# Hybrid decoder block: the last expert batch's down projection by column quarters, and a final store in three pieces

### What is the reference?

```python
y = jnp.zeros((B * L, D), dtype=F32)
for e in range(N_EXPERTS):
    h = jax.nn.silu(xt @ w_gate[e]) * (xt @ w_up[e])
    y = y + combine[:, e:e + 1] * (h @ w_down[e]).astype(F32)
...
h = h + y
h = rms_norm(h, final_norm_w)
return h[:, N_META:]
```

### What was edited?

The last batch's down weights of all four experts are fetched as 16 pieces of 256 KB, by column quarters (runs of 1 KB). PE runs the last batch quarter by quarter (`last_downs`): 8 down matmuls of 256 columns, then DVE's copy of the quarter, then the combine matmuls for both token tiles with 256 columns each. All four copies are DVE's, none is ACT's. The sums of columns 512 to 767 and 768 to 1023 move to banks 3 and 1, both tiles side by side in a bank, for which the seeds and, in the other batches, the second half's combine are cut into pieces of 256 columns. ACT squares columns 0 to 511, 512 to 767 and 768 to 1023 of each tile, in that order; one Exp serves both tiles. Tile 0 is stored by SP, columns 0 to 767 of tile 1 by ACT's own queue, the last 256 columns of tile 1 by SP. The last batch stands outside the loops of ACT and DVE. Cut to its core (of the last two pieces only the new lines):

```diff
-        last_in, half_sum = sem("last_in"), sem("half_sum")
+        last_in, part_sum = sem("last_in"), sem("part_sum")
+
+        QUARTERS = [slice(k * 256, (k + 1) * 256) for k in range(4)]
+        quarter_in = [None, x_in[0], x_in[1], last_in]
+        quarter_before = [0, 16, 16, 0]
+
+        def sum_of(t, k):
+
+            return bank[2 * t][:, (k % 2) * 256:(k % 2 + 1) * 256] if k < 2 else bank[7 - 2 * k][:, t * 256:(t + 1) * 256]
...
+            def down_signal(e):
+                return (twin_in if NC + e in TWINS else slot_in)[NC + e]
+
             def load_last(first_expert):
 
                 sp.wait_ge(up_used, N_BATCH - 1)
                 load_unit(first_expert, True, NC - 1)
                 sp.dma_start(fnorm_b, final_norm_w.unsqueeze(0).broadcast_to([P, D])).then_inc(h_in, 16)
-                load_unit(first_expert, True, NC)
-                for half in range(2):
-                    cols = slice(half * 512, (half + 1) * 512)
-                    for e in range(1, EPB):
+                for k, cols in enumerate(QUARTERS):
+                    for e in range(EPB):
                         sp.dma_start(down_of(e, True)[:, :, cols],
-                                     w_down_c[:, first_expert + e, :, cols]).then_inc(last_in if half else twin_in[NC + e], 16)
+                                     w_down_c[:, first_expert + e, :, cols]).then_inc(quarter_in[k] if k else down_signal(e), 16)
...
-            for t in range(TT):
-                sp.wait_ge(out_ready, t + 1)
-                if t:
-                    sp.wait_ge(out_a, 1)
-                sp.dma_start(out[0, t * P:(t + 1) * P, :], result[:, t, :]).then_inc(stored, 16)
-            sp.wait_ge(stored, 16 * TT)
+            sp.wait_ge(out_ready, 1)
+            sp.dma_start(out[0, 0:P, :], result[:, 0, :]).then_inc(stored, 16)
+            sp.wait_ge(out_ready, 2)
+            sp.dma_start(out[0, P:2 * P, 768:D], result[:, 1, 768:D]).then_inc(stored, 16)
+            sp.wait_ge(stored, 16 * 3)
...
-                return pe.matmul(bank[2 * t + i // 2][:, (i % 2) * 256:(i % 2 + 1) * 256], ident,
-                                 h_tok[:, t, i * 256:(i + 1) * 256], start=(i % 2 == 0), stop=False, skip_group_check=True)
+                return pe.matmul(sum_of(t, i), ident, h_tok[:, t, i * 256:(i + 1) * 256],
+                                 start=(i == 0 or i >= 2 and t == 1), stop=False, skip_group_check=True)
...
-            def combine_part(b, half, t):
-
-                pe.wait_ge(down_d if half else down_a, b + 1)
-                last = pe.matmul(bank[2 * t + half][:, :], pickT[:, t, :], dsb[:, half * 512:(half + 1) * 512],
-                                 start=False, stop=False, skip_group_check=True)
-                last.then_inc(combined if half and t == TT - 1 else half_sum, 1)
+            def last_downs(b, odd):
+
+                bank_of = (bank[6][:, 0:256], bank[7][:, 0:256], bank[4][:, 0:256], bank[6][:, 256:512])
+                for k, cols in enumerate(QUARTERS):
+                    if k:
+                        pe.wait_ge(quarter_in[k], quarter_before[k] + 16 * EPB)
+                    for fc in range(2):
+                        for e in range(EPB):
+                            last = pe.matmul(bank_of[k][CAP * e:CAP * (e + 1), :], hidT[:, fc, CAP * e:CAP * (e + 1)],
+                                             down_of(e, odd)[:, fc, cols], start=(fc == 0), stop=(fc == 1), tile_position=(0, CAP * e))
+                    last.then_inc(down_used, 1)
+                    pe.wait_ge(down_d, b + k + 1)
+                    for t in range(TT):
+                        last = pe.matmul(sum_of(t, k), pickT[:, t, :], dsb[:, cols],
+                                         start=False, stop=False, skip_group_check=True)
+                        last.then_inc(combined if k == 3 and t == TT - 1 else part_sum, 1)
...
+                if last_one:
+                    last_downs(b, odd)
+                    return
                 for half in range(2):
-                    if last_one and half:
-
-                        combine_part(b, 0, 0)
-                        pe.wait_ge(last_in, 16 * (EPB - 1))
                     for fc in range(2):
                         for e in range(EPB):
                             last = pe.matmul(bank[6 + half][CAP * e:CAP * (e + 1), :], hidT[:, fc, CAP * e:CAP * (e + 1)],
                                              down_of(e, odd)[:, fc, half * 512:(half + 1) * 512], start=(fc == 0), stop=(fc == 1),
                                              tile_position=(0, CAP * e))
                     last.then_inc(down_used, 1)
-                if last_one:
-                    for half, t in ((0, 1), (1, 0), (1, 1)):
-                        combine_part(b, half, t)
-                    return
                 for half in range(2):
                     pe.wait_ge(down_a if half == 0 else down_d, b + 1)
                     for t in range(TT):
-                        last = pe.matmul(bank[2 * t + half][:, :], pickT[:, t, :], dsb[:, half * 512:(half + 1) * 512],
-                                         start=False, stop=False, skip_group_check=True)
+                        for o, cols in [(bank[2 * t][:, :], slice(0, 512))] if half == 0 else [(sum_of(t, k), QUARTERS[k]) for k in (2, 3)]:
+                            last = pe.matmul(o, pickT[:, t, :], dsb[:, cols], start=False, stop=False, skip_group_check=True)
...
+                if last_one:
+                    return
                 act.wait_ge(down_used, 2 * b + 1)
                 act.activation(dsb[:, 0:512], bank[6][:, :], ACT.Copy).then_inc(down_a, 1)
 
             batch(0)
-            with act.Fori(1, N_BATCH) as b:
+            with act.Fori(1, N_BATCH - 1) as b:
                 batch(b)
+            batch(N_BATCH - 1, last_one=True)
...
+            def squares(t, k, src):
+                cols = slice(0, 512) if k == 0 else QUARTERS[k]
+                return act.activation(osq2[:, t, cols], src, ACT.Square, accum_out=sc[:, 8 + k, t:t + 1])
+
+            for k in (0, 2, 3):
+                if k == 3:
+                    act.wait_ge(combined, N_BATCH)
+                else:
+                    act.wait_ge(part_sum, 4 + k)
+                for t in range(TT):
+                    squares(t, k, bank[2 * t][:, :] if k == 0 else sum_of(t, k)).then_inc(ssq3_ready, 1)
+            act.wait_ge(ssq3_ready, 3 * TT)
+            act.wait_ge(var3_ready, 1)
             for t in range(TT):
+                last = act.activation(rstd[:, t:t + 1], sc[:, 11, t:t + 1], ACT.Ln, scale=1.0 / D, bias=ssq[:, t:t + 1])
+            link(last)
+            act.activation(rstd[:, 0:TT], rstd[:, 0:TT], ACT.Exp, scale=-0.5).then_inc(rstd3_ready, 1)
+            act.wait_ge(rstd3_ready, 1)
             act.wait_ge(weighted, 1)
+            act.activation(result[:, 1, 0:768], result[:, 1, 0:768], ACT.Copy, scale=rstd[:, 1:2]).then_inc(out_a, 1)
+            act.wait_ge(out_a, 1)
+            act.dma_start(out[0, P:2 * P, 0:768], result[:, 1, 0:768]).then_inc(stored, 16)
...
+            with dve.Fori(1, N_BATCH - 1) as b:
                 make_pick(b)
                 after_pick(b)
+            last_b = N_BATCH - 1
+            make_pick(last_b)
+            after_pick(last_b, last_one=True)
+            bank_of = (bank[6][:, 0:256], bank[7][:, 0:256], bank[4][:, 0:256], bank[6][:, 256:512])
+            for k, quarter in enumerate(QUARTERS):
+                dve.wait_ge(down_used, 2 * last_b + k + 1)
+                dve.tensor_copy(dsb[:, quarter], bank_of[k]).then_inc(down_d, 1)
...
             dve.wait_ge(h_in, 16 * (TT + 1))
+            dve.wait_ge(ssq3_ready, TT)
+            for t in range(TT):
+                tt(result[:, t, 0:512], bank[2 * t][:, :], fnorm_b[:, 0:512], ALU.mult)
+            dve.wait_ge(ssq3_ready, 2 * TT)
+            link(tt(ssq[:, 0:TT], sc[:, 8, :], sc[:, 10, :], ALU.add))
+            ts(ssq[:, 0:TT], ssq[:, 0:TT], 1.0 / D, EPS, ALU.mult, ALU.add).then_inc(var3_ready, 1)
+            for t in range(TT):
+                last = tt(result[:, t, 512:768], sum_of(t, 2), fnorm_b[:, 512:768], ALU.mult)
+            last.then_inc(weighted, 1)
+            dve.wait_ge(weighted, 1)
             dve.wait_ge(rstd3_ready, 1)
+            for t in range(TT):
+                last = stt(result[:, t, 768:D], sum_of(t, 3), rstd[:, t:t + 1], fnorm_b[:, 768:D], ALU.mult, ALU.mult)
+                if t == 0:
+                    last = ts(result[:, 0, 0:768], result[:, 0, 0:768], rstd[:, 0:1], None, ALU.mult)
+                last.then_inc(out_ready, 1)
```

More of the change, by code:

```diff
@@ L1329, in _ @@
                             pe.wait_ge(f_acc, e * 4 + k + 1)
-                            last = pe.matmul(bank[k][:, :], ident, dsb[:, 0:512], start=False, stop=False, skip_group_check=True)
+                            for o, cols in ([(bank[2 * t][:, :], slice(0, 512))] if half == 0 else
```

(33 more changed lines are left out.)

### What does the profiler show before the change?

One profiled execution on the slowest core, in us unless ns is written; L12 is line 12 of the kernel. 1 busy time (PEld: TensorE's weight loads), 2 busy tenths in 40 slices (PEclk: granted clock), 3 DMA queues, 4 the chain that ended last, 5 costly groups with the idle time before them and its releaser, 6 DMA issues.

```text
span 662.7 us, 14404 instructions
## 1 busy us (share of the span) xinstructions
PE 605.3 (91%) x5942; PEld 509.6 (77%) x5942; DVE 336.4 (51%) x737; ACT 266.3 (40%) x594; POOL 51.0 (8%) x107
## 2 busy tenths in 40 slices
PE   8999999999998998999999999999999777686874
PEld 7999998888998888999899999998544533344461
DVE  5344339999978868464757378625112110110112
ACT  6245548666778545324532665414100010100003
POOL 8400000000000002100310120000000000000000
PEclk9899999999999999999999999999999987897999
DMA  9754554232533313121223259999989999999994
GB/s 295 233 189 132 190 173 146 65 128 66 190 127 129 127 66 129 65 66 65 65 65 112 81 168 343 421 422 423 422 341 424 426 424 423 428 427 422 423 418 161
DMA packets 68560, 156.04 MB, mean 235 GB/s; under 512 B 4818, under 2 KB 54116, under 8 KB 56596
## 3 DMA queue, kind: packets, MB, share of 16 engines
q1 hardware_dynamic: 67136, 154.89, 61.2%
q0 software_dynamic: 176, 0.17, 0.2%
q10 hardware_dynamic: 1188, 0.12, 0.2%
HBM read 154.12 MB, written 1.05 MB: 234 GB/s over the span
## 4 chain that ended last, share of the span: by engine, by line
PE 64%; DMA 11%; DVE 8%; SPq 7%; ACT 7%; issue 3%; ACTq 0%; DVEq 0%
PE bank L834 32%; DMA arena<-in_expert_w_gate_dram 8%; PE bank L1250 6%; SPq L506 6%; PE bank L1026 5%; PE bank L819 3%; DMA arena<-in_expert_w_down_dram 3%; PE bank L1004 2%; DVE ring_lo L327 2%; PE bank L1275 2%; PE bank L1231 2%; PE bank L935 2%; ACT w_hi L322 1%; PE bank L1286 1%; SPq L599 1%
## 5 line engine op out<-in xcount | busy, mean ns | idle before, releaser
L834 PE MATMUL bank<-uT_hi,w_hi 128*128 128x272 f32 (+1 forms) x568 | 170.2, 300 | 3.4 <-issue 2.5
L834 PE MATMUL bank<-uT_hi,ring_lo 128*128 128x272 f32 (+1 forms) x568 | 162.6, 286 | 0.0
L834 PE MATMUL bank<-uT_lo,w_hi 128*128 128x272 f32 (+1 forms) x568 | 162.2, 286 | 0.0
L327 DVE TENSOR_TENSOR ring_lo<-arena,w_hi 128x1024 fp32r<-128x1024 f32 x88 | 108.9, 1239 | 53.8 <-ACT w_hi L322 53.5
L834 PEld LDWEIGHTS bank<-uT_hi,w_hi 128*128 128x128 f32 x568 | 107.7, 190 | 7.4 <-issue 5.8
L834 PEld LDWEIGHTS bank<-uT_lo,w_hi 128*128 128x128 f32 x568 | 107.8, 190 | 1.1 <-issue 0.5
L834 PEld LDWEIGHTS bank<-uT_hi,ring_lo 128*128 128x128 f32 x568 | 107.6, 189 | 0.0
L322 ACT ACTIVATE w_hi<-arena 128x1024 fp32r<-128x1024 f32 x88 | 92.0, 1053 | 0.5 <-DMA arena<-in_w_in_dram 0.3
L1250 PE MATMUL bank<-arena 128*32 128x256 f32 x1024 | 65.3, 412 | 21.8 <-DMA arena<-in_expert_w_gate_dram 21.8
L1250 PEld LDWEIGHTS bank<-arena 128*32 128x32 f32 x1024 | 35.2, 118 | 46.8 <-issue 25.5
L1849 DVE SCALAR_TENSOR_TENSOR arena<-arena 128x272 f32<-128x272 f32 x72 | 37.8, 525 | 8.0 <-ACT arena L1412 6.3
(11 more groups left out here) (365 smaller groups left out, 1025.2 us busy)
## 6 DMA issues: line engine op xcount, KB each, us to landing
arena<-in_w_in_dram SPq DMA_DIRECT2D x36, 1024.0 KB, 5.0
arena<-in_expert_w_gate_dram SPq DMA_DIRECT2D x32, 1024.0 KB, 25.2
arena<-in_expert_w_up_dram SPq DMA_DIRECT2D x32, 1024.0 KB, 21.8
arena<-in_expert_w_down_dram SPq DMA_DIRECT2D x29, 1024.0 KB, 20.7
arena<-in_w_branch_attn_dram SPq DMA_DIRECT2D x4, 1024.0 KB, 5.2
arena<-in_w_branch_dn_dram SPq DMA_DIRECT2D x4, 1024.0 KB, 5.2
arena<-in_w_out_dram SPq DMA_DIRECT2D x4, 1024.0 KB, 8.4
arena<-in_expert_w_down_dram SPq DMA_DIRECT2D x6, 512.0 KB, 18.2
```

The lines of the kernel that those rows point to most:

```text
L327: nc.vector.tensor_tensor(low_of(SPLIT[q]), src, w_hi[q % NSPLIT].bitcast(F32), ALU.subtract).then_inc(w_lo_ready, 1)
L834: last = pe.matmul(ps[:, 0:b.shape[2]], a[:, c, :], b[:, c, :], start=(c == 0 and i == 0), stop=(c == NC - 1 and i == 2))
```

### What were the times without the change?

| | |
|---|---|
| median of 3 runs (lowest, highest) | 664.55 us (664.52, 665.68) |
| the profiled execution's own time | 664.40 us |
| its span, first to last instruction | 662.7 us |
| PE busy, share of the span | 605.3 us, 91% |
| DVE, ACT, POOL busy | 336.4 us, 266.3 us, 51.0 us |
| mean granted TensorE clock | 0.978 |
| moved by DMA | 156.04 MB, mean 235 GB/s over the span |

### What happened to the run time?

The kernel needs nearly the same time, 0.39% more.

The changed kernel is slower: 666.97 us median (666.84 to 668.22, 8 runs) against 664.54 (8 runs), ratio 1.0039, 95% interval [1.0026, 1.0052]. The forecast was 666.6, in a range of 665.0 to 668.2, with slower likeliest. The runs of both kernels spread by a few us that arise ahead of the expert batches, so profiles are laid over each other at the start of the last batch's gate matmuls ("gate start": 637.75 in the kernel before, 639.12 here). From the first batch's gate matmuls to the last batch's it is 179.6 to 179.9 us in all thirteen profiles of this document, so the smaller combines of the other batches cost nothing. From gate start to the end of the span it is 24.95 us before and 27.38 after: +2.43, the difference of the medians.

What follows compares the result with a forecast made beforehand. Weights bound the expert batches; the end depends on when the last down weights can be multiplied and the 11.27 us after. Last down matmuls 3.06 later, tail 0.91 shorter: +2.15 on 664.40, forecast 666.6 us, range 665.0 to 668.2.

Steps and rivals of the forecast that it cites:

- PE's start: Last batch's first down matmuls: PE starts at 647.02 us, after hidT, with no wait for down weights.
- One round: Last batch, per quarter: down matmuls 1.12, copy 0.425, semaphore 0.06, two combines 0.885, together 2.49 us.
- The fetch: Last batch's down weights in 1 KB runs: 338 GB/s, last quarter landing 2.1 us later, hidden with 1.0 us to spare.
- The tail: From PE's start on the last quarter to the end: first store issued at 5.71, then 4.65, total 10.36 us against 11.27.
- the gain of 0.91: Tail behind the last down piece: 10.36 us instead of 11.27, from one shared Exp, smaller last square, no second Ln/Exp pass.
- the landing: Rival: the last quarter's DMA landing, not PE's round trips, sets the end; 665.0 us, chance 0.18.
- Small pieces: Rival: 256 KB pieces starve the DMA queue, rate 274 GB/s, time 668.5 us; chance 0.06.
- The lower clock: Part of the rival "something beside the sum": lower granted clock in PE's gaps, some us more; chance 0.03 with instruction fetch.

Runs made afterwards that it cites:

- e3: Changed kernel with the next quarter's down matmuls issued ahead of the combine of the quarter before: 665.0 us, ratio 0.9997 to the kernel before.
- e5: Changed kernel with DVE's copy of each of the four quarters done twice: ratio 1.0049 to the kernel before.
- e1: Changed kernel with the old down-weight fetch (expert 0 whole, then halves of experts 1 to 3): 668.76 us, ratio 1.0054 to the kernel before.
- e8: Changed kernel with down weights fetched and worked as one half, then two quarters, down matmuls ahead of combines: ratio 0.9984 to the kernel before.
- e2: Kernel before with the quarter fetch alone (16 pieces of 256 KB), PE still working by halves: ratio 1.0015 to the kernel before.

### Why was the prediction right?

The cause was the one named: `last_downs` waits for its own copy in each quarter, and this ends later than the DMA. e3 (order alone, -2.9 us), e5 (copy doubled, +1.78) and e1 (old fetch, nothing back) show it. Term by term:

- *PE's start*: 9.27 us after gate start predicted (647.02 - 637.75), 9.25 measured.
- *One round*: 2.49 predicted, 2.68 measured. Down matmuls 1.14 to the copy's start (1.12 predicted), copy and semaphore 0.48 (0.485), but the combines hold PE for 1.06 (649.99 to 651.05) instead of 0.885. That was the term mis-sized. I took it from eight instructions of 512 columns in an unbroken row and halved it with the columns. In e3 eight instructions of 256 columns take 1.99 and four 1.13, so 0.215 is what one more costs; four make 0.86, and 0.2 of the 1.06 does not shrink with the columns. It is not PE's wait for DVE: e3 has the same 1.06 (648.84 to 649.90) where PE has not waited. What it is stays open. Three rounds make 0.57 us, so the last quarter starts 3.61 us later than the last half did, not 3.06.
- *The fetch*: 338 GB/s and 2.1 us predicted, 379 and 0.84 measured (14.52, 14.53 and 14.55 against 13.68). The rows I took the rate from were single transfers with pauses between them, DMA share 0.95 and 1.01; behind a full queue the share is 1.09. That this is the reason is argued, not shown. It was hidden either way, with 2.8 us to spare instead of 1.0.
- *The tail*: first square 2.78 after the last quarter's start (2.77 predicted); Ln at 4.01 instead of 3.8, because DVE needed 0.79 from its copy to the first weighing, not 0.46. SP's store of tile 0, for which 5.71 stood, goes out at 5.88. The first store of all is ACT's, at 5.72; the prediction had its data ready at 5.6, ahead of SP's, and yet counted from SP's. That 5.72 meets 5.71 is luck. From the first store to the end it is 4.37 (662.13 to 666.5) where 4.65 was carried over from the kernel before: SP's end is 0.4 shorter, which is nothing of the tail's work, and the last data leave 0.1 later behind the first issue. So the gain of 0.91 became 1.18.

Sum: 3.61 - 1.18 = +2.43, where 3.06 - 0.91 = +2.15 stood. That the two lie so close is in part luck: the longer rounds and SP's shorter end have opposite signs. The rivals: the landing did not set the end, and could have only with another order (e3, e8). Small pieces did not starve the queue: 16 of 256 KB ran at 379 GB/s. By an estimate from the table beside the Trainium skill's rule of DMAs of at least 1 MiB (DMA: Bandwidth & Descriptors, "Bandwidth"; measured on DMAs issued from GpSimd) they would lie between its 138 GB/s for 64 KB and 341 for 1 MB; the trace, with 379, does not agree. What was measured is 423, 402 and 379 GB/s for runs of 8, 2 and 1 KB; the pieces shrank along with the runs, 1 MB, 512 and 256 KB, so which of the two costs the rate is not shown. The lower clock, which I had among the unlikely cases, did not come in the changed kernel, but came in e1 and e2.

### What carries over to other kernels?

Cutting the last transfer finer pays only if the work behind it is a pipeline: write the engine's order so that piece k+1's matmuls stand ahead of whatever waits for another engine's copy of piece k, or every cut adds a full round trip (2.68 us here; in e3, with the next matmuls ahead, 2.06 from one combine to the next). Read what a short group of matmuls costs from a group of its size: halving a longer row leaves out the part that does not shrink, 0.2 us here. And ahead of a wait that a change lengthens, look at the granted clock: 1.5 us of idle PE cost e2 1.6 us in the matmuls that followed.

### What was not expected of the hardware?

PE's clock after a gap: e2's second half ran in part at 1.2 GHz (granted 0.55, 3.54 us instead of 1.92) after 1.50 us without work, and seven filler matmuls in the gap kept it at 2.4. In e1 it fell in the combine that starts 1.6 us after a wait of 1.22 had ended, while the kernel before has a wait of 1.22 in the same place and kept its clock; what sets these apart stays open. The other is SP's end: the same branch took 0.5 us or 0.2 to the next instruction, in both profiles of each kernel, and an instruction fetch stands behind the end where it is long.
